# A decoder layer on eight cores: staged embeddings, the embeddings product one unit later, bias rows in steps

### What is the reference?

```
h = layer_norm(DN_ALPHA * x + mix, ln1_g, ln1_b)          # mix: the token mixer, before
ffn = (silu(h @ w_ffn_gate) * (h @ w_ffn_up)) @ w_ffn_down
h = layer_norm(DN_ALPHA * h + ffn, ln2_g, ln2_b)
gate = sigmoid(h @ w_ple_gate + b_ple_gate)
y = h + gate * (p @ w_ple_proj)                            # p: 256 embeddings for each token
```

### Which lines change?

The embeddings come in five loads through the staging buffers of the weights, and GpSimd casts them into weight buffers that the fifth group (G = 4) has left. ScalarE's 17 casts and the tile loads go. In the last group VectorE's embeddings product for the tile of unit u stands in unit u + 1, behind that unit's addition and ahead of its statistics. The bias rows are made in six steps, one behind each of the first six units of the fourth group (G == 3).

```
    def dve(e):
-            def bias_rows():
+            def bias_rows(step):
                 b, hi = xsl[0], xsl[1][:, 0:512].bitcast(BF16)
+                if step == 0:
                     e.memset(onb[:], 1.0).then_inc(s["bp0"], 1)
                     e.memset(bpr[:], 0.0).then_inc(s["bp0"], 1)
+                if step == 1:
                     e.wait_ge(s["d_bpg"], 16)
                     e.tensor_copy(out=hi, in_=b[:]).then_inc(s["bp0"], 1)
+                if step == 2:
                     e.wait_ge(s["bp0"], 3)
                     e.tensor_copy(out=bpr[0:1, :], in_=hi[0:1, :]).then_inc(s["bp0"], 1)
                     e.tensor_tensor(out=b[:], in0=b[:], in1=hi, op=ALU.subtract).then_inc(s["bp0"], 1)
...
             for G in range(1, NG - 1):
-                if G == 2:
-                    bias_rows()
                 for b in range(NB):
                     for c in range(n_chunks(G)):
                         gate_mul(G, b, c)
                         Gd, ts = prev_tiles(G, b, c)
                         for t in ts:
                             add_down(Gd, t)
+                        if G == 3 and b < 2:
+                            bias_rows(4 * b + c)
             G = NG - 1
             for u in range(len(LAST)):
-                t_prev = GATE[u]
+                t_prev = GATE[u - 1] if u else None
                 if u < 4 * NB:
                     gate_mul(G, u // 4, u % 4)
...
                 elif LAST[u] is not None:
                     add_down(G, LAST[u])
+                if t_prev is not None:
+                    ple(t_prev)
+                if LAST[u] is not None:
                     stats(e, NT + LAST[u])
                     norm(e, NT + LAST[u])
-                if t_prev is not None:
-                    ple(t_prev)
+            ple(GATE[-1])
...
    def act(e):
-            p_cast(0)
-            p_cast(1)
             for u in range(len(LAST)):
...
-                    if t + 2 < NT:
-                        p_cast(t + 2)
...
    def pool(e):
+            e.wait_ge(s["pe_u"], CH[NG - 1, 0, 0])
+            for i in range(5):
+                g.stage_out(e, ("p", i), p_part(i))
             for u in range(4, len(LAST)):
...
    def sp(e):
-            p_load(0)
-            p_load(1)
+            for i in range(5):
+                g.stage_in(e, ("p", i))
             for t in range(NT):
-                if t + 2 < NT:
-                    p_load(t + 2)
                 e.wait_ge(s["y"], 2 * t + 2)
```

More of the change, by code:

```diff
@@ L77 @@
     "ln scan ex en qd kd sw rt rot lns scans exs els qs ks0 ktes kds s0b vm nrms "
-    "d_x0 d_x1 d_gbc d_bbc d_bpg d_p0 d_y0 d_t0 d_t1 "
+    "d_x0 d_x1 d_gbc d_bbc d_bpg d_y0 d_t0 d_t1 "
     "pe_wo r1 st mv t2 rs2 lnc lnr hb pe_g pe_u sg act pe_dn radd gsc bsc "
-    "pTb pe_gt pe_pp bp0 bp gsig gmul y cm").split()
+    "pe_gt pe_pp bp0 bp gsig gmul y cm").split()
 GROUPS = {"A": "fqgv", "B": "vkqg"}
@@ L111, in weight_loads @@
             out += [(("wpp", k), "pool") for k in range(2)]
+    out += [(("p", i), "pool") for i in range(5)]
     return out
@@ L148, in build @@
     xT_d = din("xT", [4, 4, 128, 1024]); xsT_d = din("xsT", [128, 1024])
-    pT_d = din("pT", [NT, 128, 256])
+    pT_d = din("pT", [5, 128, 1024])
     sa_d = din("sa", [8, 128, 1024]); sb_d = din("sb", [8, 128, 1024])
@@ L182, in src_of @@
             return wpg[name[1] * 128:(name[1] + 1) * 128, :], (1, 1024)
+        if name[0] == "p":
+            return (pT_d[4][:, 0:256], (1, 256)) if name[1] == 4 else (pT_d[name[1]], (1, 1024))
         if name[0] == "wpp":
@@ L240, in build @@
         ffn = phase_ffn(nc, s, ps, locals_of(
-            hT=hT, R=R, stage=stage, sbt=sbt, x_ap=x_ap, y_ap=y_ap, pT_d=pT_d, ln1g=ln1g,
+            hT=hT, R=R, stage=stage, sbt=sbt, x_ap=x_ap, y_ap=y_ap, ln1g=ln1g,
             ln1b=ln1b, ln2g=ln2g, ln2b=ln2b, bpg=bpg, stage_in=stage_in, stage_out=stage_out, wait_cast=wait_cast))
@@ L1352, in phase_ffn @@
         onb = g.sbt(st_, "onb", [128, 128], BF16)
-        pTf = g.sbt(st_, "pTf", [128, 2, 128])
-        pTb = [g.sbt(st_, "pTb%d" % i, [128, 2, 128], BF16) for i in range(2)]
         gs = xsl
@@ L1398, in phase_ffn, with p_part, p_tile @@
         GATE[UNITS0 - 1:UNITS0 + 2] = [None] + [t for t in GATE[UNITS0 - 1:UNITS0 + 2] if t is not None]
+        def p_part(i):
+            if i == 4:
+                return wus[0][:].rearrange("p a b -> p (a b)")[:, 0:256]
+            return wgs[0][:].rearrange("p a b -> p (a b)")[:, 1024 * i:1024 * i + 1024]
+        def p_tile(t):
+            return p_part(t // 4)[:, 256 * (t % 4):256 * (t % 4) + 256].rearrange("p (k n) -> p k n", k=2)
         def u_bank(G, m):
@@ L1445, in sp @@
         def sp(e):
[L1446 to L1449, removed]
             for t in range(2, K0):
@@ L1552, in ple @@
                 wait_turned(NT + t)
-                e.wait_ge(s["pTb"], t + 1)
+                g.wait_cast(e, ("p", t // 4))
                 for q in range(2):
@@ L1566, in ple @@
                     for k in range(2):
-                        r = e.matmul(ps[(B_U[1], B_T)[q]][:], lhsT=pTb[t % 2][:, k, :], rhs=wpp_bf[:, k, half(q)], start=(k == 0), stop=(k == 1))
+                        r = e.matmul(ps[(B_U[1], B_T)[q]][:], lhsT=p_tile(t)[:, k, :], rhs=wpp_bf[:, k, half(q)], start=(k == 0), stop=(k == 1))
                     r.then_inc(s["pe_pp"], 1)
@@ L1633, in silu @@
                 e.activation(out=sgt[m % 2][:, 0:n], in_=ps[B_G][:, 0:n], func=AF.Silu).then_inc(s["sg"], 1)
[L1635 to L1639, removed]
             for u in range(UNITS0):
@@ L1713, in dve, with bias_rows @@
         def dve(e):
-            def bias_rows():
+            def bias_rows(step):
                 b, hi = xsl[0], xsl[1][:, 0:512].bitcast(BF16)
[L1717 to L1730, removed]
+                if step == 0:
+                    e.memset(onb[:], 1.0).then_inc(s["bp0"], 1)
+                    e.memset(bpr[:], 0.0).then_inc(s["bp0"], 1)
+                if step == 1:
+                    e.wait_ge(s["d_bpg"], 16)
+                    e.tensor_copy(out=hi, in_=b[:]).then_inc(s["bp0"], 1)
+                if step == 2:
+                    e.wait_ge(s["bp0"], 3)
+                    e.tensor_copy(out=bpr[0:1, :], in_=hi[0:1, :]).then_inc(s["bp0"], 1)
+                    e.tensor_tensor(out=b[:], in0=b[:], in1=hi, op=ALU.subtract).then_inc(s["bp0"], 1)
+                if step == 3:
+                    e.wait_ge(s["bp0"], 5)
+                    e.tensor_copy(out=hi, in_=b[:]).then_inc(s["bp0"], 1)
+                if step == 4:
+                    e.wait_ge(s["bp0"], 6)
+                    e.tensor_copy(out=bpr[32:33, :], in_=hi[32:33, :]).then_inc(s["bp0"], 1)
+                    e.tensor_tensor(out=b[:], in0=b[:], in1=hi, op=ALU.subtract).then_inc(s["bp0"], 1)
+                if step == 5:
+                    e.wait_ge(s["bp0"], 8)
+                    e.tensor_copy(out=bpr[64:65, :], in_=b[64:65, :]).then_inc(s["bp"], 1)
             def gate_mul(G, b, c):
@@ L1859, in make_in_maps @@
             "xsT": f(xs.reshape(128, 8, 128).transpose(2, 1, 0).reshape(128, 1024)),
-            "pT": f(np.concatenate([inputs["p_prompt"][0, c], inputs["p_sample"][0, 16 * c:16 * c + 16].reshape(128, 256)], 0)
-                    .reshape(NT, 128, 2, 128).transpose(0, 3, 2, 1).reshape(NT, 128, 256)),
+            "pT": f(np.concatenate([inputs["p_prompt"][0, c], inputs["p_sample"][0, 16 * c:16 * c + 16].reshape(128, 256),
+                                    np.zeros((3 * 128, 256), np.float32)], 0)
+                    .reshape(5, 4, 128, 2, 128).transpose(0, 4, 1, 3, 2).reshape(5, 128, 1024)),
             "sa": states(inputs["state_hgrn"]), "sb": states(inputs["state_ret"]),
```

### Where does the old version spend its time?

The page is one execution under the profiler, slowest core; times in us unless marked ns, Lnnn a source line. Parts: engine busy times, 40 slices in busy tenths (PEclk is TensorE's granted clock), DMA queues, the critical chain, the costliest instruction groups (busy, mean ns, idle before and its releaser), DMA issues.

```text
span 1164.1 us, 17414 instructions; the slowest of 8 cores (1155.2 to 1164.1 us)
## 1 busy us (share of the span) xinstructions
PE 995.9 (86%) x5121; PEld 487.8 (42%) x5220; DVE 698.1 (60%) x1235; ACT 347.6 (30%) x587; POOL 315.8 (27%) x267
## 2 busy tenths in 40 slices
PE   3968677777988986789999998899999998999857
PEld 1534333333534443334445444344454453444433
DVE  0278758778577777688964346453443444676665
ACT  1545444525456463331211111011111111322322
POOL 5425342302443222023244002212012000333334
PEclk9989889989999999899999999899999999999989
DMA  9715252519453452367666201515014000233333
GB/s 295 246 23 154 87 212 73 177 28 209 115 139 88 125 157 83 73 152 166 173 151 209 81 1 51 167 43 176 1 25 143 1 10 9 53 85 95 96 95 96
DMA packets 94588, 126.95 MB, mean 109 GB/s; under 512 B 57632, under 2 KB 63136, under 8 KB 94496
## 3 DMA queue, kind: packets, MB, share of 16 engines
q1 hardware_dynamic: 40608, 112.45, 30.9%
q10 hardware_dynamic: 53888, 13.38, 7.3%
HBM read 94.61 MB, written 17.83 MB: 97 GB/s over the span
## 4 chain that ended last, share of the span: by engine, by line
PE 54%; DVE 18%; issue 8%; ACT 6%; DMA 6%; POOL 4%; ACTq 2%; DVEq 1%; SPq 0%; POOLq 0%
PE psb L1526 12%; PE psb L1517 11%; PE psb L1540 11%; PE psb L552 8%; PE psb L1494 5%; DVE R L1751 2%; DVE st L1686 2%; DMA stage<-w_out 2%; DVE R L1702 2%; POOL rs L1804 2%; ACTq L1618 2%; PE psb L610 2%; ACT hb L1609 2%; DVE Z L982 1%; DMA stage<-wl 1%
## 5 line engine op out<-in xcount | busy, mean ns | idle before, releaser
L1540 PE MATMUL psb<-wds,actb 128*128 128x512 bf16 x729 | 180.2, 384 | 20.8 <-DVE R L1751 11.3
L1740 DVE TENSOR_TENSOR actb<-sgt,psb 128x512 bf16<-128x512 f32 (+2 forms) x110 | 66.7, 606 | 214.0 <-PE psb L1526 175.4
L1517 PE MATMUL psb<-hT,wgs 128*128 128x512 bf16 (+2 forms) x864 | 181.0, 350 | 6.2 <-ACT sgt L1633 5.2
L1526 PE MATMUL psb<-hT,wus 128*128 128x512 bf16 (+2 forms) x870 | 180.0, 349 | 3.2 <-DVE R L1675 2.6
L1633 ACT ACTIVATE sgt<-psb 128x512 f32<-128x512 f32 (+2 forms) x110 | 58.7, 533 | 369.6 <-PE psb L1517 340.0
L1751 DVE TENSOR_TENSOR R<-psb,R 128x512 f32<-128x512 f32 x204 | 136.9, 687 | 38.6 <-PE psb L1540 31.2
L1517 PEld LDWEIGHTS psb<-hT,wgs 128*128 128x128 bf16 x880 | 86.4, 99 | 90.0 <-issue 10.8
L1804 POOL TENSOR_TENSOR rs<-t2a,cm 128x1 f32<-128x1 f32 x34 | 44.2, 1300 | 285.7 <-DVE t2a L1691 285.7
L1526 PEld LDWEIGHTS psb<-hT,wus 128*128 128x128 bf16 x880 | 86.5, 98 | 80.0 <-issue 5.6
L552 PE MATMUL psb<-R,wA 128*128 128x512 bf16 x371 | 95.9, 407 | 25.8 <-POOL wA L231 19.6
L1540 PEld LDWEIGHTS psb<-wds,actb 128*128 128x128 bf16 x748 | 72.7, 99 | 107.6 <-issue 30.8
(11 more groups left out here) (177 smaller groups left out, 1317.5 us busy)
## 6 DMA issues: line engine op xcount, KB each, us to landing
stage<-wl SPq DMA_DIRECT2D x22, 512.0 KB, 5.2
stage<-wd SPq DMA_DIRECT2D x22, 512.0 KB, 5.3
stage<-wg SPq DMA_DIRECT2D x20, 512.0 KB, 5.1
stage<-wu SPq DMA_DIRECT2D x20, 512.0 KB, 5.4
xsl<-xp SPq DMA_DIRECT2D x16, 512.0 KB, 5.4
yp<-R SPq DMA_DIRECT2D x16, 512.0 KB, 2.9
stage<-xT SPq DMA_DIRECT2D x12, 512.0 KB, 6.6
R<-wl SPq DMA_DIRECT2D x10, 512.0 KB, 8.4
```

The lines of the kernel that those rows point to most:

```text
L1517: r = e.matmul(ps[B_G][:, 0:n], lhsT=wgs[G % 2][:, k, hs(c)], rhs=hT[:, k, t0:t0 + n], start=(k == 0), stop=(k == 7))
L1526: r = e.matmul(ps[bank][:, 0:n], lhsT=wus[G % 2][:, k, hs(c)], rhs=hT[:, k, t0:t0 + n], start=(k == 0), stop=(k == 7))
L1540: r = e.matmul(ps[B_D[q]][:], lhsT=actb[(G * NB + b) % 2][:, c, hs(t - BTILES[b][0])], rhs=wds[G % 2][:, c, half(q)], start=(c == 0), stop ...
L1740: e.tensor_tensor(out=actb[(G * NB + b) % 2][:, c, 0:n], in0=sgt[m % 2][:, 0:n], in1=ps[u_bank(G, m)][:, 0:n], op=ALU.mult).then_inc(s["ac ...
```

### What were the times without the change?

| what | value |
|---|---|
| median of three runs | 1170.61 us (1168.83 to 1172.01) |
| the profiled execution's own time | 1165.68 us |
| span of its slowest core, shown in the rows | 1164.1 us |
| TensorE matmul busy (PE) | 995.9 us, 86% |
| VectorE busy (DVE) | 698.1 us, 60% |
| ScalarE busy (ACT) | 347.6 us, 30% |
| GpSimd busy (POOL) | 315.8 us, 27% |
| chain that ended last | PE 54%, DVE 18%, issue 8%, ACT 6%, DMA 6%, POOL 4% |

### What was predicted before the run?

The prediction took the third group's VectorE bias stall and the last group's loop through VectorE, GpSimd and ScalarE to pace the kernel: 1170.6 - 9 + 16.5 - 0.6 = 1177.5 us, range 1172 to 1183.

### Faster or slower?

Change in run time: +0.55%.

The changed kernel took 1174.82 us (median of 12 runs, 1172.68 to 1177.22) beside 1168.36 us (1163.21 to 1172.01) for the kernel before in as many runs; the ratio is 1.0055, 95% interval 1.0042 to 1.0068. It is slower, by some 6.5 us (4.9 to 7.9).

The account below looks back on a forecast made before the run.

Parts of the forecast that it names:

- The sum: Whole kernel: 1170.6 - 9 + 16.5 - 0.6 = 1177.5 us, range 1172 to 1183; slower given 0.73.
- The loop paces the last group: Last group: units follow a loop, not TensorE; 10.42 us between down-projection additions, where a unit's 46 matmuls need 9.9.
- The product's price, 12 units at 1.38 us: Last group, units 7 to 18: embeddings product between addition and statistics lengthens the loop, 16.5 us in all.
- TensorE's later banks: Last group: TensorE gets more idle time per unit, with no price counted; its earlier inputs bring no gain.
- The bias rows, 9 us: Third group's start: 8 us stall and slower matmuls behind it are saved; the steps fit VectorE's gaps in the fourth group.
- The embeddings' casts, 0.6 us: ScalarE's removed casts mostly stood in waiting time; only the last delays a copy, by 0.6 us; GpSimd's casts stand idle.
- The strongest other side, 1161 us: Last group: product hidden by unseen slack or TensorE's earlier bank release, only savings stay, near 1161 us; faster given 0.1.

### Why was the prediction right in direction, and too high by 2.7 us?

**Main cause.** The changed kernel is slower because VectorE's embeddings product now stands between the down-projection's addition and the statistics, on the loop that paces the last group; with the product put back alone, and everything else of the change kept, the kernel took 1159.45 us, ratio 0.9931 to the kernel before, where the whole change gives 1.0055. The product's place costs 14.5 us; the bias rows in six steps give back 9.1 us (putting them back in one piece raised the ratio to 1.0133); the embeddings' new way alone measured 1.0016 (0.9998 to 1.0034). Each of these differences is known to some 2 or 3 us.

The traces, one execution of each kernel, show the same parts without what lies ahead of them: us from the third group's first weight cast to a core's last instruction, mean of the eight cores and range.

| kernel | us |
|---|---|
| before | 445.2 (444.0 to 446.0) |
| the whole change | 450.4 (448.5 to 452.2) |
| the change with the product put back | 436.4 (436.0 to 437.0) |
| the change with the bias rows in one piece | 459.2 (457.3 to 461.4) |
| the embeddings' new way alone | 444.7 (443.3 to 445.9) |

The product's place costs 14.0 us here; the steps save 8.8 (8.3 with the product put back), and the embeddings' new way 0.5.

**The sum: right, in part by luck.** The forecast was 1170.6 - 9 (bias rows) + 16.5 (product) - 0.6 (casts) = 1177.5 us, that is 6.9 us more, and 6.5 (4.9 to 7.9) were measured. Of the 2.7 us by which 1177.5 was too high, 2.2 are the kernel before: 1170.61 us in the three runs from which the forecast started, 1168.36 in twelve. The price of the product was put 2 us too high, and the sum came out so near because, by the times, the other two parts together gave back less than the 9.6 us forecast: 8.1 (ratio 0.9931).

**The loop paces the last group: right.** The prediction took 10.42 us from addition to addition to be a ring through three engines and the transpose (addition, statistics, GpSimd's root, normalization, ScalarE's copy, transpose issue and silu, gate product), and TensorE's 46 matmuls of a unit, 9.9 us, to fit inside it. Two idle operations of 128x512 on VectorE between addition and statistics, with the real product in its old place, made the loop 11.43 us and the whole kernel 1175.65 us, ratio 1.0067. In the old place the product was free: VectorE was idle for 2.31 us even behind it, waiting for silu. The Trainium skill (Perfetto Trace Analysis, Identifying the Most-Contended Engine) finds the engine to work on by its occupancy, the share of time in which it is busy. In this trace occupancy alone does not lead to the place that counts: VectorE is busy for 59% of the span, yet an operation moved in its queue decided the outcome, because the idle gap in which it had stood was of no use ahead of the statistics.

**The product's price, 12 units at 1.38 us: mis-sized.** This term of the sum was too large. The price was 1.16 us per unit (11.58 against 10.42), 13.9 us in 12 units. (A thirteenth unit, the last, has a product and a normalization too; there the product stood ahead of the addition already, and the unit grew by 0.1 to 0.5 us.) The 1.38 us counted the product's 1.28 us and a gap of 0.10 to the next operation. But the statistics used to start 1.38 us after the addition's start, since they wait for its end; with the product between, the product starts 1.20 us after the addition and the statistics 1.19 us after the product, 2.39 in all: the price on VectorE is 1.01 us, as the two idle operations show too. Another 0.15 us comes from GpSimd: its addition of the product now runs just ahead of its root, and the root takes 1.54 us where it took 1.39 with the product put back, and 1.39 with the idle operations, where the addition is out of its way.

**No more than a trace of TensorE's later banks.** A bank is a part of TensorE's output memory, which the product reads and so gives free for the next matmuls. The prediction expected more idle time of TensorE and no price for it. TensorE's waits for the product's banks did grow (waits from 880 us on, before, core 4: us in total, times, longest):

```profile
PE psb L1567 <- DVE xsl L1758: 11.1, 10, 2.2
```

The same in the changed kernel, core 7, from 870 us on:

```profile
PE psb L1570 <- DVE xsl L1757: 21.4, 12, 4.7
```

With two idle operations in the place and the product behind the normalization they grew nearly as much (18.8 to 22.3 us on the eight cores), so most of the growth follows from the longer loop and not from the later product. One of the waits shows in the loop. Behind the longest eight matmuls took 3.49 us at a granted clock of 0.53, near the lower level of 1.2 GHz (they take 1.89 in the next unit, at 1.00), and silu came late for TensorE's sake (timeline of the changed kernel, core 7):

```profile
1005.27 0.72 PE L1570 MATMUL psb<-wpp_bf,wgs 128*128 128x512 bf16 x2 [4.71 <-DVE xsl L1757]
...
1005.79 3.49 PE L1564 MATMUL psb<-w,hT 128*128 128x512 bf16 x8
...
1014.15 0.60 ACT L1636 ACTIVATE sgt<-psb 128x512 f32<-128x512 f32 x1 [2.22 <-PE psb L1529]
```

In the chain that ended last (core 7) the second halves of four additions in a row stand so:

```profile
1003.85 0.68 DVE R L1750
...
1016.12 0.68 DVE R L1750
...
1027.70 0.68 DVE R L1750
...
1039.26 0.68 DVE R L1750
```

That is 12.27 us once, then 11.58 and 11.56. So the late banks and the clock cost 0.7 us in this unit; elsewhere on this core the longer loop hides them. On the other cores, too, one or two units run 0.4 to 0.9 us over; what held each of them up was not traced.

In one unit, the last but one, TensorE's clock gave time back, which the prediction did not have. With the product put back TensorE waits 8.43 us there and its next eight matmuls run at a clock of 0.50; in the changed kernel it has work until later, waits 3.00 us, and they run at 1.00 (timelines of core 7, the product put back and then the whole change):

```profile
1125.30 3.57 PE L1543 MATMUL psb<-wds,actb 128*128 128x512 bf16 x8 [8.43 <-DVE actb L1739]
...
1140.52 1.89 PE L1543 MATMUL psb<-wds,actb 128*128 128x512 bf16 x8 [3.00 <-DVE actb L1739]
```

The time from the normalization before to this unit's is 11.7 us on three cores of the changed kernel, core 7 among them, and 13.4 with the product put back: 1.7 us less. On the other five cores the wait is 4.7 us and most of it is not gained.

**The bias rows, 9 us: right.** The prediction took the saving to be a stall of 8 us at the third group's start and the slow matmuls behind it. The times gave 9.1 us, and the traces show where it lies. GpSimd's first weight casts of the third and the fourth group stand so in the changed kernel (timeline, core 0):

```profile
720.90 3.01 POOL L234 CAST wgs<-stage 128x1024 bf16<-128x1024 f32 x3 [71.16 <-PE psb L1529]
...
772.91 3.01 POOL L234 CAST wgs<-stage 128x1024 bf16<-128x1024 f32 x3 [27.66 <-PE psb L1529]
```

And with the bias rows in one piece (core 0):

```profile
719.49 6.74 POOL L234 CAST wgs<-stage 128x1024 bf16<-128x1024 f32 x4 [72.55 <-PE psb L1529]
...
779.51 3.01 POOL L234 CAST wgs<-stage 128x1024 bf16<-128x1024 f32 x3 [36.47 <-PE psb L1529]
```

The third group thus takes 52.0 us instead of 60.0; on the eight cores the difference is 8.0 to 8.9 us. The fourth group, which now has the steps, takes 87.3 us in both. The steps fit VectorE's gaps in the fourth group, the longest only just (timeline of the changed kernel, core 7):

```profile
795.66 1.89 PE L1520 MATMUL psb<-hT,wgs 128*128 128x512 bf16 x8
...
796.72 0.42 DVE L1725 COPY bpr<-xsl 1x1024 bf16<-1x1024 bf16 x1
797.17 1.99 DVE L1726 TENSOR_TENSOR xsl<-xsl 128x1024 f32<-128x1024 f32 x1
...
799.38 0.69 DVE L1739 TENSOR_TENSOR actb<-sgt,psb 128x512 bf16<-128x512 f32 x1 [0.22 <-PE psb L1529]
...
800.84 1.89 PE L1520 MATMUL psb<-hT,wgs 128*128 128x512 bf16 x8
```

Only 0.22 us is left ahead of the gate product, and the unit is 5.18 us of back-to-back matmuls. The Trainium skill (Perfetto Trace Analysis, Optimizing Scalar/DVE Operations) says that where an unsaturated VectorE causes bubbles on other engines, breaking up instructions may finish work sooner; the trace agrees in kind, with 9.1 us, though here no instruction was broken up: a run of nine operations was spread over six units, and moved to a later group. No run tells the spreading from the moving.

**The embeddings' casts, 0.6 us: not shown.** The prediction saw ScalarE's casts in time in which it waited for the normalization anyway, all but the last. The kernel with this part alone measured 1.0016 (0.9998 to 1.0034), which is no gain; its trace is 0.5 us shorter in the mean of the cores (444.7 against 445.2), less than the cores differ among themselves. A small gain and a small cost both stay open.

**The strongest other side, 1161 us, did not come.** It had the product hidden in its new place by slack in the loop or by TensorE's earlier banks; the loop of 11.58 us shows no such slack. Its figure names what the other two parts are worth: with the product put back the kernel took 1159.45 us.

### What carries over to other kernels?

Before an operation is moved in an engine's queue, find the ring that paces the units and ask on which side of the engine's wait the operation lands: behind the last operation that the ring needs it runs in idle time, ahead of it each unit pays for most of it (here 1.16 us for a product of 1.28), however idle the engine is on the whole. To test such a ring, put operations that nobody reads into the place in question: they show the price of the place apart from the data that move. Compare the time of a unit, not only the total, which other units can shift. Work without an early deadline, such as constants made once, did well in steps in the gaps of a stretch that TensorE paces, and badly in one piece ahead of an addition that frees its banks.

### What did the runs show of the hardware that was not expected?

VectorE's subtractions and casts of the bias rows, which work on SBUF (a core's working memory), and GpSimd's casts hold each other up, and the one that starts second pays. Two pairs from the steps in the changed kernel's fourth group show it (timeline, core 7):

```profile
788.24 1.21 DVE L1719 TENSOR_TENSOR xsl<-xsl 128x1024 f32<-128x1024 f32 x1
788.28 2.07 POOL L234 CAST wus<-stage 128x1024 bf16<-128x1024 f32 x1 [0.25 <-DMA stage<-wu]
...
797.05 1.04 POOL L234 CAST wds<-stage 128x1024 bf16<-128x1024 f32 x1 [0.34 <-DMA stage<-wd]
797.17 1.99 DVE L1726 TENSOR_TENSOR xsl<-xsl 128x1024 f32<-128x1024 f32 x1
```

A subtraction of this size takes 1.21 us when it starts just ahead of a cast, and the cast then 2.07; started just behind a cast it takes 1.99, and the cast 1.04. VectorE's own casts do likewise: 0.69 us on core 7, and 1.55 on core 3, where it starts just behind a GpSimd cast. The Trainium skill (SBUF — State Buffer, Who interferes with whom) has a port pair that GpSimd shares with VectorE's copies and casts in some modes, and with its operations on two SBUF inputs; the one that comes second is said to wait until the first is done. The trace agrees, with these numbers.

In one piece at the third group's start, beside GpSimd's weight casts, both lose: GpSimd's four casts took 6.74 us, 1.69 each, where three took 3.01 in the changed kernel, 1.00 each (the rows shown for the bias rows). VectorE's nine operations took 8.97 us together (core 0), and 7.16 as steps (core 7) or 8.09 (core 3). So a small part of the length of the piece was its place beside the casts; the steps meet casts too, only fewer.
